# fp32 column-tiled modulation rows, and merge-gate bias added by VectorE, in a two-layer hybrid encoder kernel

### What is the reference?

```python
c_act = jax.nn.silu(c)
for layer in range(DEPTH):                                   # 2
    mod = c_act @ w_ada[layer] + b_ada[layer]                # [1, 1024] @ [1024, 6144]
    sh1, sc1, gt1, sh2, sc2, gt2 = jnp.split(mod, 6, axis=-1)
    h = _rms(x, g_mix[layer]) * (1 + sc1) + sh1
    x = x + gt1 * _token_mixers(h, ...)
    h = _rms(x, g_ffn[layer]) * (1 + sc2) + sh2
    f = _swiglu(h, w1_d, w3_d, w2_d) if layer == 0 else _moe(h, ...)
    x = x + gt2 * f
return _rms(x, g_final)

# the end of _token_mixers
merged = sum(sigmoid(h @ w_mg[g] + b_mg[g]) * (branches[g] @ w_br[g]) for g in range(3))
return merged @ w_o
```

### What does the change do?

The modulation rows are computed in plain fp32 from the ring itself, without a split. The four 128-row pieces of a slab go to four column tiles of 32 of the array: each product has a stationary operand of 128 by 32 and writes 32 partitions of the bank. A group is thus eight products, after which 32 equal partitions in each of four bands hold a quarter of the sum. VectorE copies the bank to SBUF, and a second job, `modr`, multiplies it with a constant 128 by 128 matrix of 1/32, which adds the bands and spreads the row to all partitions; VectorE then adds the row of b_ada. The second job of a group stands one group later in TensorE's order, or, in the levels, after the level's Y and YT products. GpSimd makes all low parts that are left. The bias product of the merge gates is gone: ScalarE's queue loads each bias row broadcast to all partitions, VectorE adds it as it takes the gate from its bank, and the sigmoid runs in place on SBUF. The expert stage's buffer `hs` now shares its place with the new buffers; the expert stage's instructions are the same.

```diff
@@ -82,12 +82,20 @@
+def mod_groups(s, l, pieces):
+
+    where = [(piece, hf) for piece in pieces for hf in range(2)]
+    for i, (piece, hf) in enumerate(where):
+        mod_group(s, l, piece, hf)
+        if i:
+            s.add(("modr", l, *where[i - 1]))
+    s.add(("modr", l, *where[-1]))
+
+
 def schedule():
...
     for l in range(DEPTH):
-        for piece in (0, 1):
-            for hf in range(2):
-                mod_group(s, l, piece, hf)
+        mod_groups(s, l, (0, 1))
         s.add(("cols", l))
@@ -111,6 +119,8 @@
                 s.add(*([("Y", l, lev, t)] if lev < LEVELS - 1 else []), ("YT", l, lev, t))
+            if lev < 5:
+                s.add(("modr", l, *LEVEL_MODS[lev - 1]))
         for t in range(NT):
@@ -176,17 +184,13 @@
-    made, out = {"low_pool": 0, "low_dve": 0}, []
-    for (kind, *where), _, _ in slabs:
-        who = "low_pool"
-        if kind == "ada":
-            l, k, col = where
-            piece = col // D
-            if piece in (0, 1, 2, 5) and (k == 1 or l == 0 and piece < 2):
-                who = "low_dve"
-        made[who] += 1
-        out.append((who, made[who]))
-    return out, made
+    made, out, w = 0, [], []
+    for (kind, *where), _, freed in slabs:
+        if kind != "ada":
+            made += 1
+        out.append(freed if kind == "ada" else ("low_pool", made))
+        w.append(made)
+    return out, {"low_pool": made}, w
@@ -266,7 +270,10 @@
         cactf = sb("cactf", [P, KD])
-        cact = sb("cact", [P, 2, KD], F32R)
+        late = sb("late", [P, 4 * D])
+        LATE_AT = nc.sbuf_base - 4 * 4 * D
+        part = late[:, 0:2 * W512].rearrange("p (i n) -> p i n", i=2)
+        sum32 = sb("sum32", [P, P])
         bglar = sb("bglar", [2, P])
@@ -361,7 +368,7 @@
         xgT = [hT[:, :, :, b * P:(b + 1) * P] for b in range(2)]
-        hs = sb("hs", [P, 2, NT, D], F32R)
+        hs = nc.alloc_sbuf_tensor_at("hs", [P, 2, NT, D], F32R, offset=LATE_AT)
         pick = nc.alloc_sbuf_tensor_at("pick", [P, 2, NT, P], F32R, offset=MOD_AT + 4 * D)
@@ -526,6 +535,7 @@
             chain(pool.memset(ones[:], 1.0))
+            chain(pool.memset(sum32[:], 1.0 / 32.0))
             for i, v in enumerate((EPS, 1.0, LN_DKB, 0.0)):
@@ -585,8 +595,8 @@
                     continue
-                pool.wait_ge(S("high_ready"), n + 1)
-                w = wsplit[:, n % SPLITS, :, 0:kt, 0:width]
+                pool.wait_ge(S("high_ready"), highs[n])
+                w = wsplit[:, (highs[n] - 1) % SPLITS, :, 0:kt, 0:width]
                 pool.tensor_tensor(w[:, 1], ring[:, n % RING, 0:kt, 0:width], w[:, 0].bitcast(F32), ALU.subtract) \
@@ -690,10 +698,37 @@
+            parts = [0]
+
             def mod_products(l, piece, hf):
-                def operands(k0, w, kk, xp, wp):
-                    return cact[:, xp, k0 + kk:k0 + kk + 1].broadcast_to([P, P]), w[:, wp, kk, :]
-                group([("mod", l, piece, hf)], 2, [(0, slice(0, W512), operands, True)])
+
+                o = begin(("mod", l, piece, hf))
+                for si in range(2):
+                    n = ns[0]
+                    ns[0] += 1
+                    pe.wait_ge(S(f"slab{n % RING}"), 16 * (n // RING + 1))
+                    for kk in range(4):
+                        ins = mm(o[32 * kk:32 * kk + 32, :],
+                                 cactf[:, 4 * si + kk:4 * si + kk + 1].broadcast_to([P, 32]), ring[:, n % RING, kk, :],
+                                 si == 0, si == 1)
+                    if si == 0:
+                        ins.then_inc(S("slab_mid"), 1)
+                end(ins)
+
+            def mod_rows(l, piece, hf):
+
+                parts[0] += 1
+                pe.wait_ge(S("part_ready"), parts[0])
+                o = begin(("modr", l, piece, hf))
+                end(mm(o[:], sum32[:], part[:, (parts[0] - 1) % 2, :], True, True))
+
+            def mod_pieces(l, pieces):
+                where = [(piece, hf) for piece in pieces for hf in range(2)]
+                for i, (piece, hf) in enumerate(where):
+                    mod_products(l, piece, hf)
+                    if i:
+                        mod_rows(l, *where[i - 1])
+                mod_rows(l, *where[-1])
@@ -704,12 +739,10 @@
             pe.transpose(banks[7][:, 0:8], crow[:], ident[0:8, 0:8]).then_inc(S("c_turned"), 1)
-            pe.wait_ge(S("cact_low"), 1)
+            pe.wait_ge(S("cact_ready"), 1)
+            pe.wait_ge(S("consts_ready"), 1)
             for l in range(DEPTH):
-                for piece in (0, 1):
-                    for hf in range(2):
-                        mod_products(l, piece, hf)
-                pe.wait_ge(S("consts_ready"), 1)
+                mod_pieces(l, (0, 1))
                 pe.wait_ge(S("small_landed"), SMALLS * (l + 1))
@@ -829,6 +862,8 @@
                         scores(("YT", l, lev, t), lambda hh: hd(XB, t, hh), lambda hh: hd(DT, t, hh))
+                    if lev < 5:
+                        mod_rows(l, *LEVEL_MODS[lev - 1])
                 for t in range(NT):
@@ -914,15 +947,9 @@
                 turn_y(1)
-                pe.wait_ge(S("bmg_landed"), 48 * (l + 1))
                 for g in range(3):
                     for hf in range(2):
-                        def bias(opened):
-                            for t in range(NT):
-                                mm(opened[t][:], ones[32 * g:32 * g + 1, :],
-                                   bmg[32 * g:32 * g + 1, hf * W512:(hf + 1) * W512], True, False)
-
-                        token_group([("mg", l, g, hf, t) for t in range(NT)], hT, pre=bias)
+                        token_group([("mg", l, g, hf, t) for t in range(NT)], hT)
                         pe.wait_ge(S("yT_ready"), l * 6 + 2 * g + 2)
@@ -1088,11 +1115,14 @@
                     hi[0] += 1
+                    if plan.slabs[n][0][0] == "ada":
+                        continue
                     kt, width = plan.slabs[n][1]
                     act.wait_ge(S(f"slab{n % RING}"), 16 * (n // RING + 1))
-                    if n >= SPLITS:
-                        act.wait_ge(S(plan.slabs[n - SPLITS][2][0]), plan.slabs[n - SPLITS][2][1])
-                    act.activation(wsplit[:, n % SPLITS, 0, 0:kt, 0:width], ring[:, n % RING, 0:kt, 0:width],
+                    w = highs[n] - 1
+                    if w >= SPLITS:
+                        act.wait_ge(S(plan.slabs[weights[w - SPLITS]][2][0]), plan.slabs[weights[w - SPLITS]][2][1])
+                    act.activation(wsplit[:, w % SPLITS, 0, 0:kt, 0:width], ring[:, n % RING, 0:kt, 0:width],
                                    ACT.Copy).then_inc(S("high_ready"), 1)
@@ -1160,8 +1190,7 @@
             act.wait_ge(S("c_turned"), 1)
-            chain(act.activation(cactf[:], banks[7][:, 0:8], ACT.Silu))
-            done("cact_ready", act.activation(cact[:, 0, :], cactf[:], ACT.Copy))
+            done("cact_ready", act.activation(cactf[:], banks[7][:, 0:8], ACT.Silu))
             act.wait_ge(S("consts_ready"), 1)
@@ -1312,8 +1341,7 @@
                 load("gffn_landed", grow, g_ffn[l:l + 1, :].broadcast_to([P, D]))
-                for g in range(3):
-                    load("bmg_landed", bmg[32 * g:32 * g + 1, :], b_mg[l, g:g + 1, :])
+                load("bmg0_landed", bmg[0], b_mg[l, 0:1, :].broadcast_to([P, D]))
@@ -1321,18 +1349,16 @@
                 y_high(0)
+                load("bmg1_landed", bmg[1], b_mg[l, 1:2, :].broadcast_to([P, D]))
                 y_high(1)
+                load("bmg2_landed", bmg[2], b_mg[l, 2:3, :].broadcast_to([P, D]))
                 m = 0
...
                         for t in range(NT):
-                            key = ("mg", l, g, hf, t)
-                            b = job(key)
-                            if m >= 2:
-                                act.wait_ge(S("merged_ready"), l * 12 + m - 1)
-                            chain(act.activation(mg_s[m % 2], b[:], ACT.Sigmoid))
-                            act.sem_inc(S(f"bank_free{WHERE[key][0]}"), 1)
-                            act.sem_inc(S("mgate_ready"), 1)
+                            ahead(("mg", l, g, hf, t))
+                            act.wait_ge(S("mgsum_ready"), l * 12 + m + 1)
+                            done("mgate_ready", act.activation(mg_s[m % 2], mg_s[m % 2], ACT.Sigmoid))
                             m += 1
@@ -1509,32 +1535,32 @@
-            def mod_low(l, piece, hf):
-
-                for n, (key, _, _) in enumerate(plan.slabs):
-                    ours = lows_by[n][0] == "low_dve" and key[0] == "ada"
-                    if ours and (key[1], key[3]) == (l, piece * D + hf * W512):
-                        w = wsplit[:, n % SPLITS]
-                        v.wait_ge(S("high_ready"), n + 1)
-                        tt(w[:, 1], ring[:, n % RING], w[:, 0].bitcast(F32), ALU.subtract).then_inc(S("low_dve"), 1)
+            parts = [0]
+
+            def take_part(l, piece, hf):
+
+                b = job(("mod", l, piece, hf))
```

(104 more changed lines are left out.)

### What did one profiled run look like?

How to read it: one execution, slowest core, us unless ns; L and a number is a source line. 1 busy time by engine, 2 the same in 40 slices (tenths; PEclk the granted TensorE clock), 3 DMA queues, 4 the chain that set the end, 5 groups by cost and what they waited for, 6 DMA issues and landing times.

```text
span 2346.4 us, 26016 instructions
## 1 busy us (share of the span) xinstructions
PE 2088.5 (89%) x10343; PEld 1740.6 (74%) x10343; DVE 1469.7 (63%) x1277; ACT 1218.7 (52%) x999; POOL 703.7 (30%) x227
## 2 busy tenths in 40 slices
PE   5796897987999498789798699999999999999994
PEld 3796775766887387677577588888888888888883
DVE  4566665243001546657423588888888888888884
ACT  4352234333433345123433377777777777777773
POOL 3364326764886446333675000000000000000000
PEclk8897998988999799898898799999999999999997
DMA  7343216443555634222642499999999999999992
GB/s 268 107 161 126 72 55 224 162 144 108 180 188 170 195 117 153 92 71 73 224 161 90 188 363 360 381 353 373 359 381 357 378 355 382 354 382 363 370 375 81
DMA packets 152196, 545.29 MB, mean 232 GB/s; under 512 B 18498, under 2 KB 21358, under 8 KB 109060
## 3 DMA queue, kind: packets, MB, share of 16 engines
q1 hardware_dynamic: 137136, 527.47, 61.5%
q10 hardware_dynamic: 14356, 13.99, 1.9%
q0 software_dynamic: 576, 2.10, 0.3%
HBM read 538.27 MB, written 5.24 MB: 232 GB/s over the span
## 4 chain that ended last, share of the span: by engine, by line
PE 78%; DVE 13%; ACT 3%; issue 2%; ACTq 1%; DMA 1%; POOL 1%; DVEq 0%; POOLq 0%; SPq 0%
PE bank L638 76%; DVE work L1497 6%; PE bank L642 2%; ACTq L1134 1%; ACT wsplit L1095 1%; POOL wsplit L590 1%; DVE work L1594 1%; DVE work L1507 1%; DMA work<-in_b_mg_dram 0%; DVE wsplit L1497 0%; DVE spB L1497 0%; DVE xs L1497 0%; DVE hT L1497 0%; ACT work L1125 0%; DMA ring<-in_w_ada_dram 0%
## 5 line engine op out<-in xcount | busy, mean ns | idle before, releaser
L638 PE MATMUL bank<-wsplit,hT 128*128 128x512 f32 (+1 forms) x4320 | 1021.3, 394 | 9.3 <-POOL wsplit L590 3.5
L638 PEld LDWEIGHTS bank<-wsplit,hT 128*128 128x128 f32 x4320 | 811.0, 191 | 190.3 <-issue 14.5
L590 POOL TENSOR_TENSOR wsplit<-ring,wsplit 128x2048 fp32r<-128x2048 f32 (+1 forms) x148 | 684.3, 4635 | 589.0 <-ACT wsplit L1095 588.5
L1095 ACT ACTIVATE wsplit<-ring 128x2048 fp32r<-128x2048 f32 (+1 forms) x168 | 314.2, 1882 | 455.5 <-PE bank L638 402.3
L638 PE MATMUL bank<-wsplit,act 128*128 128x512 f32 x2088 | 492.3, 393 | 7.9 <-DVEq L1544 5.9
L2023 DVE TENSOR_TENSOR wsplit<-ring,wsplit 128x2048 fp32r<-128x2048 f32 x192 | 439.1, 2291 | 87.8 <-ACT wsplit L1401 87.4
L638 PEld LDWEIGHTS bank<-wsplit,act 128*128 128x128 f32 x2088 | 393.4, 189 | 92.9 <-DVEq L1544 6.9
L1401 ACT ACTIVATE wsplit<-ring 128x2048 fp32r<-128x2048 f32 x192 | 368.2, 1919 | 146.7 <-PE bank L638 146.5
L2023 DVE TENSOR_TENSOR wsplit<-work,wsplit 128x2048 fp32r<-128x2048 f32 x144 | 329.9, 2291 | 49.0 <-ACT wsplit L1401 48.8
L1401 ACT ACTIVATE wsplit<-work 128x2048 fp32r<-128x2048 f32 x144 | 277.1, 1925 | 102.7 <-PE bank L638 102.7
L603 POOL DMA_INDIRECT work<-expert_rows,row_no x4 | 4.1, 1036 | 1004.0 <-issue 1004.0
(11 more groups left out here) (238 smaller groups left out, 1126.5 us busy)
## 6 DMA issues: line engine op xcount, KB each, us to landing
ring<-in_w_e_dram SPq DMA_DIRECT2D x192, 1024.0 KB, 6.1
work<-in_w_e_dram SPq DMA_DIRECT2D x144, 1024.0 KB, 6.1
ring<-in_w_ada_dram SPq DMA_DIRECT2D x48, 1024.0 KB, 5.2
ring<-in_w_in_dram SPq DMA_DIRECT2D x40, 1024.0 KB, 5.0
ring<-in_w_d_dram SPq DMA_DIRECT2D x30, 1024.0 KB, 5.0
ring<-in_w_mg_dram SPq DMA_DIRECT2D x24, 1024.0 KB, 4.9
ring<-in_w_br_dram SPq DMA_DIRECT2D x12, 1024.0 KB, 5.1
ring<-in_w_o_dram SPq DMA_DIRECT2D x8, 1024.0 KB, 4.9
```

Of the source, the lines that this page charges most:

```text
L590: pool.tensor_tensor(w[:, 1], ring[:, n % RING, 0:kt, 0:width], w[:, 0].bitcast(F32), ALU.subtract) \
L638: return pe.matmul(o, a, b, start=start, stop=stop, skip_group_check=True, **kw)
L1095: act.activation(wsplit[:, n % SPLITS, 0, 0:kt, 0:width], ring[:, n % RING, 0:kt, 0:width], ACT.Copy).then_inc(S("high_ready"), 1)
```

### What were the times without the change?

| | |
|---|---|
| median of 3 runs | 2351.38 us (2347.12 to 2351.68) |
| profiled execution | 2348.2 us, span 2346.4 us |
| PE busy | 2088.5 us (89%) |
| DVE busy | 1469.7 us (63%) |
| ACT busy | 1218.7 us (52%) |
| POOL busy | 703.7 us (30%) |
| mean granted TensorE clock | 0.932 |
| HBM read | 538.27 MB, 232 GB/s over the span |
| chain that ended last | PE 78%, DVE 13%, ACT 3%, issue 2% |

### Did it help?

Change in run time: -5.5%.

| | before | after |
|---|---|---|
| median | 2350.01 us (4 runs) | 2219.57 us (4 runs, 2217.67 to 2221.21) |
| ratio | | 0.9446 (95% interval 0.943 to 0.9462) |
| span of the profiled execution | 2346.4 us | 2219.4 us |
| PE / DVE / ACT / POOL busy | 2088.5 / 1469.7 / 1218.7 / 703.7 us | 1992.5 / 1402.9 / 1125.2 / 568.0 us |
| mean granted TensorE clock | 0.932 | 0.945 |

What follows compares the result with a forecast made beforehand. Only the first 1,300 us change, where the chain passes through modulation or bias rows; the experts stay untouched. Terms -17 - 18 - 12 - 22 - 24 = -93, -85 after transfers: 2266 us, range 2228 to 2305.

Steps and rivals of the forecast that it cites:

- the bias term: Merge gates: the bias products go, 27.1 us, less 3 for the sigmoid that waits for DVE: -24 us.
- the term ahead of the merge: Before the merge, 17 us of products and a 6 us bias-load wait shrink to about 12: -11 a layer, -22.
- the levels: Triangular inverse: shorter row products, then a summing product and two DVE passes, net -1.5 us in each of 8: -12.
- the column tiles overlap: Row products: eight take 2.3 to 3.5 us if column tiles overlap, 9 us one after another; overlap expected.
- the layers' starts: Without splits, layer 0's rows end near 34 us and rms near 36: -17 us; layer 1 -18.
- the forecast's 8 us for transfers: Whole kernel: something given back to transfers that now end later than TensorE, taking the sum from -93 to -85.

### Why was the prediction too small?

The change took 130.4 us off (2350.0 to 2219.6; ratio 0.9446, 0.943 to 0.9462), where the prediction summed 93 and gave 85. The main cause of the outcome is what the removed instructions had done to their neighbours beside their own time: without GpSimd's subtractions of the modulation slabs VectorE is no longer held up (43.4 us, measured by putting that work back alone), and the bias products are gone with the wait for their load and the fall of the clock behind them (47.3 us, put back alone). The rest, some 40 us, goes with the shorter row products: TensorE is busy 94.5 us with them in place of 154.6. It is not that TensorE waits less in front of them: 67.6 us before, 68.9 after. The prediction counted the direct parts and not what they did to their neighbours; the step that failed most is that it took GpSimd's subtractions for nothing but a wait of TensorE.

**Missed altogether: GpSimd held VectorE up.** The prediction took the splits of the modulation slabs for copies by ScalarE and waits of TensorE. They were also work of GpSimd, and while GpSimd subtracts a slab, a VectorE instruction with two inputs in SBUF is held up: 0.69 us alone, 4.77 us when it began inside a subtraction of 4.71 us. It happened to 53 of 53 such instructions before (159 us of stretching, part of it off the path) and to 36 of 36 after (109 us). With GpSimd made to do that work again in the changed kernel, on a scratch buffer and with nobody waiting for it, the stretching was back at 158 us and the time rose by 43.4 us to 2262.9. It is the largest thing the forecast lacked. From the first transposes of h to the levels of the triangular inverse it expected nothing and 13.5 us came, with 18.3 us of stretching a layer before and 14.2 after. From the z projections to the first gate group it expected 22 us and 43.7 came, with some 20 us of stretching a layer before and 8.6 after. The Trainium skill's page "SBUF — State Buffer", section "Who interferes with whom", states that a VectorE instruction with two SBUF inputs contends with a GpSimd instruction that reads SBUF, and calls the ports that the two share an exclusive lock. The trace agrees, with 53 of 53 stretched that read SBUF twice and 0 of 172 that read one of their two inputs from PSUM. By that rule the stretching, though not its share on the path, could have been looked for in the trace of before.

**Mis-sized: the bias term, forecast -24, and some -12 for its load (the 6 us wait in each layer that the term ahead of the merge held).** With the bias products and their load put back the changed kernel took 47.3 us more (2266.9), so the two together were worth 47, not 36. Each of a layer's six gate groups opened with a pair of one-row products. Their time was right (27.1 us for all 24), and so was the wait for their load (6.1 and 5.4 us in the chain before). What it left out is the clock: the granted clock fell to 0.50, the 1.2 GHz level, for some 3.4 us right behind three of the five later pairs of each layer, though TensorE was busy throughout, and a gate group that met it took 12.8 us where it takes 11.2: 1.6 us times 6, 10 us. Without the pairs the stage ran at 1.00. The 3 us set against it for the sigmoid behind VectorE do not show. What in these one-row products goes with the fall of the clock was not tried.

**Mis-sized: the levels, forecast -1.5 us each, -12 in all; measured -36.** A group was taken as 6.4 us before and up to 3.5 after. In the levels of the triangular inverse it was 5.8 us before and 1.9 plus a 1.0 us sum after at full clock, so 11 to 12 us a layer are TensorE's alone; the rest goes with VectorE's stretching (12.4 us a layer in the levels before, some 5 after), though the scratch subtractions, which fell mostly ahead of the levels, brought back only 1.2 and 3.7 us there.

**Right: the column tiles overlap.** The step inferred it from 64 by 64 products that started 106 ns apart; the tiled groups took 2.6 us inside the forecast's 2.3 to 3.5. Over the full width a group took 7.3 us and the kernel 42.0 us more. The Trainium skill's "TensorE: Matmul & The Clock Gate", section "Measured speedup vs the span model", has a measured 2.38 times for three column tiles. The trace agrees that such tiles overlap: four of them in plain fp32 reached 7.3 / 2.6 = 2.8 times the pace of the full-width products here.

**Wrong the other way: the layers' starts, forecast -35, measured -14.** The step said that the rows would be ready at 34 us and rms, ScalarE's part of the normalisation, at 36. The rows' slabs now keep the transfers busier (the DMA engines' share from 20 to 40 us is 1.08, 0.76 before), ScalarE's small loads were issued until 36.4 us, not 29, and the last landed at 43.7. VectorE waits for it after the first copy of the rows, so the fourth row group and three of the four summing products came behind it, to 52 us. When that wait was cut down to what the rows need, the kernel gained only 5.3 us: the last small load then landed at 47.5 us, and the normalisation collided with GpSimd's first subtractions (5.32 and 5.41 us for two passes of 1.3). The start is held by three things in turn, and the forecast saw one.

**Nothing was given back in the experts to speak of**, +5 us of 1,070; the forecast's 8 us for transfers are met by a new wait of 8.8 us for the first slab of the merge gates' weights in layer 0.

Against the forecast of 85, a rough tally is +43 for GpSimd, +11 for the bias, +11 for TensorE in the levels and -21 at the starts, 129 in all.

What stays open: the rest of the gain, 130.4 - 43.4 - 47.3 = 40 us, is put down to the shorter row products and to ScalarE's and VectorE's part of the split. Neither was taken back alone, and that the parts add up was not tried. With the rows computed over the full width of the array, and so without tiles, sum or copy, the kernel took 42.0 us more than with tiles; that run prices the tiles, not the end of the split.

### What carries over to other kernels?

When an engine's work is removed, ask in the trace which instructions of its neighbours were stretched while it ran: compare the mean of a group with its shortest instance, and look at what else was running when the long ones began. A removed product is worth its own time and also what it did to the clock of those behind it, which the granted clock by stretch shows. At a stage's start several waits lie under one another, so a term that takes one away is bounded by the next, here the last small load and then the collision.

### What did the runs show of the hardware?

- A GpSimd subtraction of 128 by 2048 from SBUF took 4.5 to 4.7 us where it ran alone. Every VectorE elementwise instruction with two SBUF inputs that began inside one was stretched (53 before, 36 after): one of 0.69 us took 4.77 us and ended half a microsecond behind the subtraction. Three scratch subtractions in a row (12.59 us) and four VectorE instructions of 0.7 us (12.82 us together) ran beside each other like that.
- Plain fp32 products with a stationary operand of 128 by 32, in four column tiles of one bank, ran at 2.8 times the pace of the full-width ones (62.1 against 174.2 us for 384 records).
- A pair of plain fp32 products of one row (four records, 1.98 us) was followed by some 3.4 us at a granted clock of 0.50, with TensorE busy before, during and after, behind 13 of the 20 later pairs of the two kernels that have them (6 of 10 before the change, 7 of 10 with the bias products put back). One more fall of this kind is in each of the traces before and after the change (at 845.5 and 87.0 us), behind 2.9 us of small products of which the last have 16 rows; every other fall there came with idle time of TensorE shortly ahead of it.
